# Decode states multiplied with C stationary on array strips, a down unit's low weights split earlier, norm sums moved later

## What was changed

Four edits. The samples' product with the old states swaps its operands: `CT` (32 tokens) is stationary in a strip of 32 array columns, four strips, each with the state of one sequence moving (128 columns); the result (tokens on the partitions) is copied to `ys` by ScalarE and turned by two transposes at the end of `outputs`, and VectorE reads the 8 useful columns per sequence from there. It stands first in `outputs`. The low weights of the third unit of each down projection are made ahead of hidden tile 17 in place of after the last tile (21). TensorE's group sum moves from the end of pairs 4, 8 and 12 to behind the first half unit of pairs 5, 9 and 13. ScalarE's part of it stays in pairs 4, 8 and 12 and moves behind `square` and `skip`.

```diff
--- before.py
+++ after.py
@@ -191,6 +191,7 @@
         xdd = mam("xdd", [P, NC + 1, P])
         yo = nc.alloc_sbuf_tensor_at("yo", [P, T], F32, offset=mam.at - 4 * P * (NC + 1))
         hT = nc.alloc_sbuf_tensor_at("hT", [P, NC - 1, P], F32, offset=mam.at - 4 * P * (NC + 1))
+        ys = nc.alloc_sbuf_tensor_at("ys", [P, 2, P], F32, offset=mam.at - 4 * P * 2)
         hst = mam("hst", [P, NC, P])
         h0s = mam("h0s", [P, DEC_BATCH, P])
         h0T = mam("h0T", [P, DEC_BATCH, P])
@@ -328,6 +329,7 @@
         hT_ready = sem("hT_ready")
         ssd_done = sem("ssd_done")
         skip_ready = sem("skip_ready")
+        ys_raw, ys_kept = sem("ys_raw"), sem("ys_kept")
         y_step = sem("y_step")
         ysq, gsum_step = sem("ysq"), sem("gsum_step")
         hp_stored, hs_stored = sem("hp_stored"), sem("hs_stored")
@@ -713,6 +715,7 @@
                 pe.wait_ge(xdd_ready, 2 * p + 2)
                 if p:
                     pe.wait_ge(h_step, 4 * p)
+                    pe.wait_ge(y_step, 5 * p - 2)
                     pe.wait_ge(ss_final, p)
                 if p in (5, 9, 13):
                     pe.wait_ge(gvar, p // 4)
@@ -735,15 +738,18 @@
 
             def outputs(p, g):
 
+                pe.wait_ge(h0t_loaded, 16 * p + 16)
+                pe.wait_ge(h_step, 4 * p + 4)
+                for r in range(2):
+                    tokens = slice(SEQ + r * S // 2, SEQ + (r + 1) * S // 2)
+                    for j in range(4):
+                        last = pe.matmul(bank[2][32 * j:32 * j + 32, r * P:(r + 1) * P], CT[:, g, tokens], h0T[:, 4 * r + j, :],
+                                         start=True, stop=True)
+                last.then_inc(ys_raw, 1)
                 pe.wait_ge(hT_ready, p + 1)
                 pe.wait_ge(m_ready, p + 1)
-                pe.wait_ge(h0t_loaded, 16 * p + 16)
                 for c in range(1, NC):
                     pe.matmul(bank[6][:, (c - 1) * L:c * L], hT[:, c - 1, :], CT[:, g, c * L:(c + 1) * L],
-                              start=True, stop=True)
-                for b in range(DEC_BATCH):
-                    at = SEQ + b * DEC_SEQ
-                    pe.matmul(bank[6][:, at - L:at - L + DEC_SEQ], h0T[:, b, :], CT[:, g, at:at + DEC_SEQ],
                               start=True, stop=True)
                 both = [slice(h * HEAD_DIM, (h + 1) * HEAD_DIM) for h in range(2)]
                 for h, rows in enumerate(both):
@@ -751,7 +757,10 @@
                 for c in range(NC):
                     cols = slice(c * L, (c + 1) * L)
                     for h, rows in enumerate(both):
-                        last = pe.matmul(bank[7][rows, cols], xdt[:, c, rows], E[p % 2][:, h, cols], start=True, stop=True)
+                        pe.matmul(bank[7][rows, cols], xdt[:, c, rows], E[p % 2][:, h, cols], start=True, stop=True)
+                pe.wait_ge(ys_kept, p + 1)
+                for r in range(2):
+                    last = pe.transpose(bank[2][:, 192 + 160 * r:192 + 160 * r + P], ys[:, r, :], ident)
                 last.then_inc(ssd_done, 1)
 
             def heads():
@@ -763,6 +772,9 @@
                     if more:
                         pe.wait_ge(evicted, m + 2 * p + 3)
                         half_unit(n + 1, 2 * p, 0, 0)
+                    if stats is not None:
+                        pe.wait_ge(ss_final, p)
+                        group_sum(stats, 3)
                     if first:
                         half_unit(n + 1, 0, 0, 1)
                     turn_x(p, first)
@@ -781,9 +793,6 @@
                         half_unit(n + 1, 2 * p, 0, 1)
                         turn_states(p)
                     outputs(p, g)
-                    if stats is not None:
-                        pe.wait_ge(ss_final, p + 1)
-                        group_sum(stats, 3)
 
                 pe.wait_ge(evicted, m)
                 half_unit(n, 0, 1, 0)
@@ -791,7 +800,7 @@
                 turn_dt()
                 b_c_products()
                 for p in range(NX):
-                    body(p, p // 4, first=p == 0, more=p < NX - 1, stats=p // 4 - 1 if p in (4, 8, 12) else None)
+                    body(p, p // 4, first=p == 0, more=p < NX - 1, stats=p // 4 - 1 if p in (5, 9, 13) else None)
 
             def group_sum(g, b):
 
@@ -1210,6 +1219,8 @@
                     act.wait_ge(h_turned, p + 1)
                     act.activation(hT[:], bank[5][:, 0:(NC - 1) * P].rearrange("p (c n) -> p c n", c=NC - 1),
                                    ACT.Copy).then_inc(hT_ready, 1)
+                    act.wait_ge(ys_raw, p + 1)
+                    act.activation(ys[:].rearrange("p r n -> p (r n)"), bank[2][:, 0:2 * P], ACT.Copy).then_inc(ys_kept, 1)
                     if more:
                         if not first:
                             act.wait_ge(z_ready, p)
@@ -1218,11 +1229,11 @@
                     act.wait_ge(evicted, TILE["xz"] + 2 * p + (5 if more else 4))
                     act.wait_ge(conv_done, 2 * ((p + 1 if more else p) + 2 * GROUPS) + 2)
                     act.activation(th[:, 0:T], yall[:, p, :], ACT.Tanh).then_inc(z_tanh, 1)
-                    if stats is not None:
-                        group_rstd(stats, 3)
                     if more:
                         square(p)
                         skip(p + 1)
+                    if stats is not None:
+                        group_rstd(stats, 3)
 
                 def skip(p):
                     act.wait_ge(conv_done, 2 * (2 * GROUPS + p) + 2)
@@ -1528,6 +1539,8 @@
                         for k in range(6, NF):
                             if k == 9:
                                 split_lo(n + 2 * NF + 1, 0)
+                            if k == 17:
+                                split_lo(n + 2 * NF + 2, 0)
                             hidden_lo(k)
                     else:
                         low(5, i + 1, 6)
@@ -1614,7 +1627,7 @@
                             split_lo(n + 2 + per * d + per - 1, 2 * per * i)
                         if per == 1 and not (first and d == 0) and gain is not None:
                             gained_lo(2 * i + d - 1, gain, q)
-                body(0, True, skip=2 if kwise else 0)
+                body(0, True, skip=2 if kwise else 1 if per == 3 else 0)
                 with dve.Fori(1, NK // 2 - 1) as i:
                     body(i)
                 body(NK // 2 - 1, splits=2 * per - 2 if last else 2 * per)
@@ -1767,7 +1780,11 @@
                     dve.wait_ge(skip_ready, p + 1)
                     dve.tensor_tensor(yd[:, 0:SEQ], yd[:, 0:SEQ], bank[7][:, :], ALU.add).then_inc(y_step, 1)
                     dve.tensor_tensor(yd[:, SEQ:T], yd[:, SEQ:T], bank[6][:, 448:512], ALU.add).then_inc(y_step, 1)
-                    dve.tensor_tensor(yo[:, L:T], bank[6][:, 0:448], E2[p % 2][:, L:T], ALU.mult).then_inc(y_step, 1)
+                    dve.tensor_tensor(yo[:, L:SEQ], bank[6][:, 0:SEQ - L], E2[p % 2][:, L:SEQ], ALU.mult)
+                    dve.tensor_tensor(yo[:, SEQ:T].rearrange("p (r b t) -> p r b t", r=2, b=4),
+                                      bank[2][:, 192:512].rearrange("p (r b m) -> p r b m", r=2, b=4)[:, :, :, 0:DEC_SEQ],
+                                      E2[p % 2][:, SEQ:T].rearrange("p (r b t) -> p r b t", r=2, b=4),
+                                      ALU.mult).then_inc(y_step, 1)
                     dve.wait_ge(y_step, 5 * p + 3)
                     dve.tensor_tensor(yd[:, L:T], yd[:, L:T], yo[:, L:T], ALU.add).then_inc(y_step, 1)
                     dve.wait_ge(z_tanh, p + 1)
```

## The computation

```python
def swiglu(h, w_gu, w_down):
    g, u = jnp.split(h @ w_gu, 2, axis=-1)
    return (jax.nn.silu(g) * u) @ w_down

# mixer, chunked scan; for the samples one chunk of 8 tokens and h_in = the old state h0
y_diag = jnp.einsum('bctgn,bcsgn->bcgts', cm, bm) * decay @ xdt      # shortened
y_off = jnp.einsum('bctgn,bcgrpn,bctgr->bctgrp', cm, h_in, jnp.exp(acs))
y = y_diag + y_off + d_skip[:, None] * xs
y = y.reshape(bsz, L, D_INNER) * jax.nn.silu(z)
yg = y.reshape(bsz, L, SSM_GROUPS, D_INNER // SSM_GROUPS)
yg = yg * lax.rsqrt(jnp.mean(yg * yg, axis=-1, keepdims=True) + NORM_EPS)
```

## Baseline

| | |
|---|---|
| time, median of 3 | 2396.92 us (2396.23 to 2401.48) |
| the profiled execution, own time | 2401.84 us |
| its span | 2399.9 us |
| mean granted TensorE clock | 0.978 |
| PE busy | 2309.9 us (96%) |
| DVE busy | 1660.2 us (69%) |
| ACT busy | 1035.3 us (43%) |
| POOL busy | 352.7 us (15%) |
| chain that ended last | PE 72%, DVE 13%, issue 8%, ACT 5%, POOL 1% |

### Its profile

The page is one execution under the profiler, slowest core; times in us unless marked ns, Lnnn a source line. Parts: engine busy times, 40 slices in busy tenths (PEclk is TensorE's granted clock), DMA queues, the critical chain, the costliest instruction groups (busy, mean ns, idle before and its releaser), DMA issues.

```text
span 2399.9 us, 45751 instructions
## 1 busy us (share of the span) xinstructions
PE 2309.9 (96%) x17219; PEld 2257.8 (94%) x17219; DVE 1660.2 (69%) x2599; ACT 1035.3 (43%) x1788; POOL 352.7 (15%) x312
## 2 busy tenths in 40 slices
PE   9999999989999999999999999999998899999997
PEld 8999999989999899999999999999997799999997
DVE  7999833668888753999952489996246459999622
ACT  5444522445665543444432344444236424444412
POOL 0000011214444422000002100000123140000011
PEclk9999999999999999999999999999999889999998
DMA  3222222335455422222222222222241012222122
GB/s 134 88 88 104 70 88 88 129 100 161 152 165 165 136 82 99 73 99 87 88 84 92 95 69 100 87 96 71 97 121 45 19 60 93 94 87 104 63 97 74
DMA packets 63651, 230.55 MB, mean 96 GB/s; under 512 B 7392, under 2 KB 7520, under 8 KB 63392
## 3 DMA queue, kind: packets, MB, share of 16 engines
q1 hardware_dynamic: 52560, 187.72, 23.1%
q0 software_dynamic: 10704, 41.10, 5.4%
q10 hardware_dynamic: 288, 0.37, 0.0%
HBM read 216.57 MB, written 14.56 MB: 96 GB/s over the span
## 4 chain that ended last, share of the span: by engine, by line
PE 72%; DVE 13%; issue 8%; ACT 5%; POOL 1%; DVEq 0%; DMA 0%; POOLq 0%; ACTq 0%
PE psum L492 34%; PE psum L566 23%; PE psum L529 8%; DVE hloB L1467 2%; DVE part L1472 1%; DVE wlo L1444 1%; DVE opraw_own L1434 1%; DVE opraw L1434 1%; DVE cacc L1649 1%; PE psum L746 1%; DVE wlo L1402 1%; ACT hhi L1001 1%; POOL probs L2118 1%; PE psum L913 1%; PE psum L725 1%
## 5 line engine op out<-in xcount | busy, mean ns | idle before, releaser
L1402 DVE TENSOR_TENSOR wlo<-wraw,whi 128x1024 fp32r<-128x1024 f32 x197 | 269.0, 1367 | 319.3 <-ACT whi L965 314.4
L965 ACT ACTIVATE whi<-wraw 128x1024 fp32r<-128x1024 f32 x189 | 200.0, 1058 | 628.3 <-PE psum L492 579.3
L566 PE MATMUL psum<-Blo,whi 128*128 128x288 f32 x1216 | 362.9, 298 | 0.0
L566 PE MATMUL psum<-Bhi,wlo 128*128 128x288 f32 x1216 | 360.6, 297 | 0.0
L566 PE MATMUL psum<-Bhi,whi 128*128 128x288 f32 x1216 | 358.8, 295 | 0.0
L492 PE MATMUL psum<-hhi,whi 128*128 128x288 f32 x1408 | 306.6, 299 | 13.8 <-DVE wlo L1402 12.7
L492 PE MATMUL psum<-hhi,wlo 128*128 128x288 f32 x1408 | 305.2, 298 | 0.0
L566 PE MATMUL psum<-Bhi,ophi_own 128*128 128x288 f32 x912 | 270.6, 297 | 11.6 <-DVE part L1472 7.6
L566 PE MATMUL psum<-Blo,ophi_own 128*128 128x288 f32 x912 | 269.0, 295 | 0.0
L566 PE MATMUL psum<-Bhi,oplo_own 128*128 128x288 f32 x912 | 268.2, 294 | 0.0
L492 PEld LDWEIGHTS psum<-hhi,whi 128*128 128x128 f32 x1408 | 228.3, 191 | 16.5 <-DVE wlo L1402 14.8
(11 more groups left out here) (308 smaller groups left out, 5107.9 us busy)
## 6 DMA issues: line engine op xcount, KB each, us to landing
wraw<-w SPq DMA_DIRECT2D x349, 512.0 KB, 3.4
A<-cum_rows POOLq DMA_DIRECT2D x16, 576.0 KB, 3.9
h0s<-ssm_state POOLq DMA_DIRECT2D x16, 512.0 KB, 4.9
h0T<-ssm_state_t POOLq DMA_DIRECT2D x16, 512.0 KB, 5.4
ssm_s<-h0s POOLq DMA_DIRECT2D x16, 512.0 KB, 3.8
x<-x_in SPq DMA_DIRECT2D x8, 288.0 KB, 6.8
y<-ybuf SPq DMA_DIRECT2D x8, 288.0 KB, 2.7
kv_kept<-cache_kv POOLq DMA_DIRECT2D x1, 1920.0 KB, 10.3
```

The costliest lines, as they stand in the source:

```text
L566: last = pe.matmul(of_p[p], wt[:, cols], m[:, p, k, :], start=k == 0 and i == 0, stop=k == NK // 2 - 1 and i == 2)
L965: act.activation(whi[n % 2][:], wraw[RAW[n]][:], ACT.Copy).then_inc(weights_hi, 1)
L1402: dve.tensor_tensor(wlo[n % 2][:], wraw[RAW[n]][:], whi[n % 2][:].bitcast(F32), ALU.subtract).then_inc(weights_lo, 1)
```

## Forecast, written ahead of the run

The prediction took TensorE (96% busy) to bound the kernel, so only its gaps and own passes count. Low weights -11.5, norm sums -6 and samples' states +1 us summed to -16.5, so 2380.4 us, between 2372 and 2389.

## Measured

Faster: a run takes 1.1% less time than it did.

The changed kernel took 2371.94 us (median of 4; 2370.09 to 2373.24) against 2397.93 us before in the same comparison, a ratio of 0.9889 (95% interval 0.9872 to 0.9906): about 26 us faster. The profiled execution took 2373.24 us, its span 2371.4 us, at a mean granted TensorE clock of 0.984 (0.978 before).

The account below looks back on a forecast made before the run.

Parts of the forecast that it names:

- earlier low weights of the third unit: Down projections: low weights ahead of the last five tiles let the third unit start while those are finished; -11.5 us.
- The mixer: The pairs of heads: norm sums counted at -6 us and the samples' product at +1 us, -5 us forecast.
- Norm sums: Between pairs of heads: products no longer wait for GpSimd and overlap the gating; -2 us each, -6 us.
- Samples' product: Samples' states in each pair: TensorE gains about 0.5 us, the tanh starts later; +1 us over 16 pairs.
- later tanh: In each pair, ScalarE copies between the transposes ahead of its tanh, which starts some 1.4 to 1.9 us later.
- longer gating: In each pair, VectorE's gating gets one operation more, 0.15 us.
- The sixteen passes: Samples' states: 1.85 us, bound by weight loads, should become 0.6 to 1.1; two transposes give back 0.5.
- VectorE's idle time ahead of gating: In the pairs, VectorE's 1.73 us of waiting ahead of gating is eaten by the later tanh.
- an ordinary pair: A pair of heads without a norm sum, 19.61 us before: net change -0.2 to +0.3 us from the samples' product.
- The rival in which the kernel gets slower: Strips run one after another, delayed tanh holds every pair: 16 to 20 us, with weak gains 2402 us; slower 0.03.

## Looking back

### Why the prediction was wrong

The direction was right; the size was not. Forecast were 2380.4 us, 16.5 us less than before, with 2372 to 2389 as the range; measured were 2371.94 us, about 26 us less and just under the range.

**The main cause of the outcome is the earlier low weights of the third unit in the four down projections.** With that edit alone the kernel went to 0.9912 of its time (-21 us, interval -28 to -15), and it is worth the same 19.6 us on top of the two mixer edits. The prediction counted -11.5 us for it. That term of the prediction's sum is the step that failed: its mechanism (the third unit starts without a wait) was right, but it was mis-sized, 11.5 us for a measured 19.6 to 21, because it priced only TensorE's idle time and put the clock behind that idle time at nothing.

*The idle time was as read.* TensorE waited about 3.16 us at each of four places, 12.7 us in all. With the low weights made ahead of hidden tile 17 it runs through: all four windows behind these places show it busy 10.00 of 10 us.

*The clock behind the idle time was left out.* In the kernel before, the granted clock of the ten microseconds right behind the four gaps was 0.72, 1.00, 0.83 and 0.70, so part of that time was at 1.2 GHz in place of 2.4 (behind the first gap the clock was 0.50 from 291.34 to 295.00 us). The next 996 matmuls took 135.57 us after the first gap and 134.56 after the third, against 133.04 after the second, which kept its clock; after the last, 960 took 130.95 us against 128.27 with the gap filled. That is 2.5, 0, 1.5 and 2.7 us, 6.7 us beside the 12.7, and together 19.4 us, which agrees with what was measured. That is the price in one trace: over the 16 gaps of four traces the loss behind a gap was 0 to 2.7 us, 1.6 on the mean, so 6.3 us for four. In the four profiled kernels that keep the gaps (before, each mixer edit alone, both together), 13 of 16 gaps were followed by such a slow stretch; at the same places of the four traces without them (the changed kernel twice, the low weights alone, the gaps filled) there was none in 16.

*Behind these gaps it is the idle time that lowers the clock.* With 22 unused products in each gap, and the wait for the low weights left where it was, the kernel took 0.9979 of its time (-5.0 us, interval -8.9 to -1.2), and the granted clock was 1.00 behind all four; over its timed runs the mean granted clock was 0.982, against 0.979 before. The Trainium skill, "TensorE: Matmul & The Clock Gate", Part 1, says of the clock that "the default state is throttled, and activity releases the throttle"; these runs agree, with 195 ns per matmul behind an idle gap and 137 behind the filled one. The same part says that what one kernel pays for a slow start varies from run to run; for gaps in mid-kernel these traces agree, since the second gap lost nothing behind it in the trace before and 2.6 us in the one with the samples' product alone, though both kernels have the same down projections.

**The mixer: -5 us forecast, -7.4 us measured** (both its edits without the low weights, interval -10.3 to -4.3). The total lies inside the interval, but timed alone the norm sums gave 0.7 us, 3.6 at most, of the 6 counted for them, so that the total came near is partly luck.

*Norm sums, -6 us forecast.* In the traces the first sum's cost in its pair went from 3.86 to 1.06 us, and the stretch of all sixteen pairs, 321.0 to 324.9 us in the three traces with the old order, took 316.1 us with the sums moved. Timed alone, the edit gave 0.9997 of the time before (0.9985 to 1.0009), so at most 3.6 us: the forecast of this edit by itself missed. Why the timed runs show less than the trace isn't settled; the spread from run to run goes with the mean granted clock (in the kernel before, 2392.3 us at 0.982 and 2402.9 and 2405.6 us at 0.976), and only one of the ten runs has a trace.

*Samples' product, +1 us forecast.* The forecast was that what TensorE gains is lost to a later tanh and a longer gating. Alone the edit gave 0.9999 of the time (0.9985 to 1.0013), which agrees in number, but not by the terms that were counted. The sixteen passes took 0.64 us, at the low end of the 0.6 to 1.1 that were counted. The Trainium skill, "TensorEngine Tiling (Array Packing)", Theoretical Speedup, has up to four times for a small dimension of 32 or less, and here it was 2.9 times (1.85 to 0.64 us), with the operands swapped as well. The tanh came 1.31 us later against the start of the pair's outputs (1.4 to 1.9 counted), and VectorE's idle time ahead of gating was used up as forecast: 33.0 us over 16 pairs before, 2.3 us after. Still an ordinary pair went from 19.61 to 19.33 us, just past the better end of the forecast's -0.2 to +0.3. About as much as these pairs gave, 3.9 us, went into two waits that the forecast did not have: TensorE's wait for GpSimd ahead of the three norm sums grew from 3.0 to 5.5 us, and its wait for VectorE behind the last pair from 4.7 to 6.0.

*Do the two edits need each other?* By the ratios the two alone give about 1 us and together 7.4, but the intervals are too wide to show that they don't just add up. What the traces show of a link is the wait ahead of the sums: the shorter product lets TensorE reach a sum at the end of a pair sooner, but the sum waits for GpSimd. With the samples' product alone that wait is 2.5 us longer; with the sum moved behind the next half unit it is gone. Against a larger link stand the lengths of the mixer: on the mean 323.1 us with neither edit, 6.9 less with the sums moved, 2.3 less with the samples' product alone, 9.0 less in the three traces with both. Part of the 7.4 us also goes with the clock, which was 0.982 on the mean of those timed runs, against 0.979 before. How the rest of the timed effects splits stays open.

**The rival in which the kernel gets slower** (strips run one after another, the later tanh holds every pair by over a microsecond) did not come: sixteen passes on four strips took 0.64 us, and a pair got shorter.

### What to carry to other kernels

Price an idle gap of TensorE in a dense stretch by two rows: its idle time, and the duration and granted clock of the matmuls right behind it; here 3.2 us of waiting cost up to 2.7 us more. When an engine gets faster, ask who releases each wait that it comes to next: where it waits for others, it arrives earlier and waits longer, as here ahead of the norm sums and behind the last pair. And when the clock differs between single executions, take the effect from the timed medians, not from the difference of two traced spans.

### What the runs showed of the hardware

Twenty-two matmuls whose result nobody reads (about 3.1 us at each of four places in the trace) made the kernel 5.0 us faster, because the granted clock stayed at 1.00. Behind a gap of 3.16 to 3.18 us the clock was lower in 13 of 16 cases. The clock also fell behind the norm sums' shorter idle times in the trace before (idle 1.08, 0.74 and 1.21 us, then 0.83, 0.83 and 0.84 in ten microseconds, the sum's product at 1052 against 592 ns), but with the samples' product alone, where each of these idle times was 1.8 to 1.9 us, only one of the three places shows it. And it fell without any idle time: in the kernel before, TensorE was busy 10.00 of 10 us from 550 to 560 us and the granted clock was 0.83, in a pair of heads that took 21.16 us in place of 19.6. So idle time is not the only thing that goes with a lower clock here; what else does, and how often it falls, is not settled by these runs.
